# Two chained transformer models on one core: the order of the items in the second model's first attention

**Profile.** The page is one execution under the profiler, slowest core; times in us unless marked ns, Lnnn a source line. Parts: engine busy times, 40 slices in busy tenths (PEclk is TensorE's granted clock), DMA queues, the critical chain, the costliest instruction groups (busy, mean ns, idle before and its releaser), DMA issues.

```text
span 3162.7 us, 42332 instructions
## 1 busy us (share of the span) xinstructions
PE 2924.1 (92%) x16421; PEld 2448.6 (77%) x16421; DVE 1099.9 (35%) x1747; ACT 679.9 (21%) x1316; POOL 1256.1 (40%) x531
## 2 busy tenths in 40 slices
PE   8998899999998999699998888999989999888798
PEld 7977678689776885688887677888878888776796
DVE  2831753238328431300232263200340013525337
ACT  3432211134312111200113142200130001313101
POOL 4810000057100000466655403566646666652586
PEclk9999999999999999899999978999999999999899
DMA  6554442445455323422222202222222222230343
GB/s 224 182 188 185 186 160 81 160 166 184 188 188 206 127 94 133 143 97 93 93 93 94 80 1 68 86 96 103 93 80 106 93 93 100 96 110 28 133 173 133
DMA packets 68295, 390.27 MB, mean 123 GB/s; under 512 B 19169, under 2 KB 20801, under 8 KB 21953
## 3 DMA queue, kind: packets, MB, share of 16 engines
q1 hardware_dynamic: 66320, 379.19, 33.3%
q10 hardware_dynamic: 1840, 9.18, 0.8%
HBM read 387.25 MB, written 1.10 MB: 123 GB/s over the span
## 4 chain that ended last, share of the span: by engine, by line
issue 30%; POOL 10%; POOLq 10%; PE 4%; DMA 3%; DVE 1%; ACT 1%; SPq 1%; DVEq 0%; ACTq 0%
POOL m_ws L1652 9%; POOLq L1651 7%; DMA m_ring<-in_panels 3%; POOLq L1664 1%; PE m_bank L1780 1%; POOL m_ws L1670 1%; POOLq L1669 1%; SPq L1609 1%; PE m_bank L1947 0%; PE m_bank L1696 0%; DVE m_ws L2268 0%; PE m_bank L1697 0%; PE m_bank L1698 0%; PE m_bank L1925 0%; PE m_bank L1912 0%
## 5 line engine op out<-in xcount | busy, mean ns | idle before, releaser
L1696 PE MATMUL m_bank<-m_aT,m_ws 128*128 128x512 f32 (+1 forms) x1792 | 632.0, 353 | 39.8 <-DVE m_aT_low L2236 17.2
L1697 PE MATMUL m_bank<-m_aT_low,m_ws 128*128 128x512 f32 (+1 forms) x1792 | 629.1, 351 | 0.0
L1698 PE MATMUL m_bank<-m_aT,m_ws 128*128 128x512 f32 (+1 forms) x1792 | 628.1, 351 | 0.0
L1652 POOL TENSOR_TENSOR m_ws<-m_ring,m_ws 128x2048 fp32r<-128x2048 f32 x127 | 593.4, 4672 | 18.7
L345 POOL TENSOR_TENSOR m_ws<-m_ring,m_ws 128x2048 fp32r<-128x2048 f32 x48 | 220.6, 4607 | 581.4 <-ACT m_ws L817 581.4
L1780 PE MATMUL m_bank<-m_ws,m_hs 128*128 128x512 f32 x1848 | 422.5, 390 | 4.2 <-POOL m_ws L1670 1.5
L1696 PEld LDWEIGHTS m_bank<-m_aT,m_ws 128*128 128x128 f32 x1792 | 345.2, 193 | 88.0 <-issue 36.8
L1780 PEld LDWEIGHTS m_bank<-m_ws,m_hs 128*128 128x128 f32 x1848 | 346.2, 188 | 79.9 <-issue 7.6
L1697 PEld LDWEIGHTS m_bank<-m_aT_low,m_ws 128*128 128x128 f32 x1792 | 345.3, 193 | 42.3
L1698 PEld LDWEIGHTS m_bank<-m_aT,m_ws 128*128 128x128 f32 x1792 | 345.0, 192 | 42.5
L1663 POOL TENSOR_TENSOR m_small<-m_small 128x1 f32<-128x1 f32 x158 | 33.6, 213 | 777.1 <-PE m_bank L1698 403.0
(11 more groups left out here) (356 smaller groups left out, 3904.0 us busy)
## 6 DMA issues: line engine op xcount, KB each, us to landing
m_ring<-in_panels SPq DMA_DIRECT2D x352, 1024.0 KB, 4.9
m_rows<-m_gg_dram ACTq DMA_DIRECT2D x6, 1024.0 KB, 4.8
m_bias<-in_rpb SPq DMA_DIRECT2D x48, 64.0 KB, 2.7
m_hT<-in_ln_rows ACTq DMA_DIRECT2D x2, 1024.0 KB, 6.4
m_con<-in_con SPq DMA_DIRECT2D x1, 1536.0 KB, 11.4
memT_ctx<-in_memT SPq DMA_DIRECT2D x1, 1024.0 KB, 5.8
x_tok<-in_x SPq DMA_DIRECT2D x1, 1024.0 KB, 14.4
memT_ctx<-in_ctx SPq DMA_DIRECT2D x1, 1024.0 KB, 7.0
```

The lines of the kernel that those rows point to most:

```text
L1652: nc.gpsimd.tensor_tensor(ws[:, p, 1, :], ring[:, p, :], ws[:, p, 0, :].bitcast(F32), ALU.subtract)\
L1696: mm(out, w, a, start=start, stop=False)
L1697: mm(out, w, a_low, start=False, stop=False)
L1698: return mm(out, w_low, a, start=False, stop=stop)
```

**Timings so far.**

- Time, median of 3 (lowest to highest): 3164.36 us (3160.9 to 3170.42)
- Profiled execution: own time / span: 3164.87 us / 3162.7 us
- Mean granted TensorE clock: 0.958
- PE busy: 2924.1 us (92%)
- DVE busy: 1099.9 us (35%)
- ACT busy: 679.9 us (21%)
- POOL busy: 1256.1 us (40%)
- First attention of the second model, first scores to last normalisation: 1804.11 to 1914.4 us of the span

**Reference program.**

```python
o_a = neighbourhood_attention(aq, ak, av, akc, avc, na_rpb)      # main tokens, 512 keys with masks
o_b = window_gqa_attention(bq, bk, bv, bkc, bvc, swa_sink)       # main tokens, 512 keys, sink in the softmax
o = jnp.concatenate([o_a, o_b, fourier_mix(fu)], axis=-1) @ w_out
x = x + gt * rms_norm(o, g_post[1])
if ctx_out:                                                      # first layer only
    oc = jnp.concatenate([context_attention(aqc, akc, avc),      # context tokens, 256 keys
                          context_attention(bqc, bkc, bvc, swa_sink),
                          fourier_mix(fuc)], axis=-1) @ w_out
```

**Modification.** The items of the first layer are listed in another order: for main tile 0 and context tile 2, and then for main tile 1 and context tile 3, the head pairs run through, with the main item and the context item in turn. The second layer's list stays as it was. All engines read the same list, and no instruction is added or taken away.

```diff
-        ITEMS = [(l, i, g) for l in range(DEPTH) for i in range(4 if l < DEPTH - 1 else 2) for g in range(6)]
+        ITEMS = [(l, i, g) for l in range(DEPTH) for i0 in range(NT) for g in range(6)
+                 for i in ((i0, i0 + NT) if l < DEPTH - 1 else (i0,))]
```

**Predicted.** TensorE's clock was taken to decide: 10.5 pairs of 8.25 us plus 6 (93 us) at full clock, 11.4 us plus 9 (129 us) at half; mixed, near 9.6 us a pair, stage 105 to 108 us, hence 3168 us, range 3153 to 3186.

**Effect.** About level: a run takes 0.45% more time than it did.

The changed kernel is slower by 0.45%: its median is 3171.65 us (3161.52 to 3185.87, 20 runs) against 3159.43 us before (3136.9 to 3170.42, 20 runs); the ratio is 1.0045, 95% interval 1.0029 to 1.0061. Its profiled execution took 3163.17 us (span 3161.0 us), near the low end of its runs, with a mean granted clock of 0.961.

A forecast was written before the change was run, and what follows sets the result against it.

The forecast's parts named there:

- TensorE's clock decides: First layer's attention stage: 10 us less than before at full clock, 26 us more at half clock.
- A pair takes 8.25 us at full clock: Main plus context item in the stage: the main items' loop of 9.4 us shrinks to 8.25 us; stage 93 us.
- A pair takes 11.4 us at half clock, bound by TensorE: Main plus context item: TensorE's work, 1.98 + 1.68 + 3.52 and up to 4.26 us, limits the pair; stage 129 us.
- The clock falls at the wait between short scores and a main item's transposes: In each pair, short scores and then a wait for a main item's exponentials were expected to make TensorE's clock fall.
- long scores bring it back: The long scores in each pair should return the clock to full, leaving about half the time at either level.
- The mean pair of 9.6 us: Stage with about half the time at either clock: near 9.6 us a pair, 105 to 108 us in all.
- The end of the stage: Time added to 10.5 pairs in the stage: 6 us at full clock, 9 us at half clock.
- the clock up throughout: Strongest way to the other side: full clock through the whole stage, 93 us, kernel about 3154 us.

The follow-up runs named there:

- third trace: Changed kernel run again without edit, a single run at another time: 3179.46 us against a median of 3157.55 us for the kernel before; stage 125.4 us.
- second trace: New order: changed kernel again without edit, 3170.94 us, ratio 1.0047, stage 118.5 us. Old order: kernel before again without edit, 3152.71 us, stage 110.4 us.
- first trace: New order: the changed kernel's profiled execution, 3163.17 us, stage 118.9 us. Old order: the kernel before, without edit, stage 110.3 us.

**Why the prediction came out, and which step of it failed.**

The forecast was 3168 us, a range of 3153 to 3186, and the largest chance, 0.48, on a change within 0.3%; measured were 3171.65 us and 0.45% slower. The time lies in the range and its direction was right. That the two times are so close is in part luck: 3168 us was 3.6 us above the 3164.36 us that I had for the kernel before from three runs, and over 20 runs that kernel took 3159.43 us, so the change cost 12.2 us, over three times what I forecast. The reason I gave, that TensorE's clock decides, was only half right.

**The main cause.** With the clock held at 2.4 GHz by extra matmuls in TensorE's idle time, the stage takes 100.7 us in the new order and 91.3 us in the old one: the new order is 9.4 us longer at the same clock, and its kernel takes 10.3 us more (3151.13 against 3140.82 us). The extra matmuls are not the cause of this: in the new order they end before the copy that TensorE waits for anyway, and in the old one, where they do fill the context items, they can, apart from the clock, only have made it longer. Without them the clock is at half for about half of the stage in either order (0.74 on average in a trace of each), and that adds nearly the same to both: 19.0 us to the old order (110.3), 18 us to the new one in two of three traces (118.9 and 118.5; 125.4 in the third). The difference between the orders as they are, 8 to 15 us, is thus mostly that of the order; what exceeds it, in the third trace, is clock.

**Why the order costs 9.4 us.** Items two apart form a chain, by their score buffers and by the order in which TensorE takes its work: scores, maxima, exponentials, ScalarE's copy of the other item's transposes, transposes, the other item's product, and the scores of the item after next. In the old order two main items close such a round in 9.3 us (4.66 an item), and two context items at full clock in at most 5.1 (2.54 an item): 7.2 us for one of each. In the new order all main items are in one chain and all context items in the other, and the pipeline goes at the pace of the slower: 8.0 to 8.4 us a pair. The short chain of the context items gains nothing. With the clock held up, moving ScalarE's copy of a context item's transposes (0.37 us) ahead of the main item's exponentials, and so out of the main items' chain, took 0.29 us off each pair (8.37 to 8.08 us, 7.97 to 7.68), which shows that this chain sets the pace.

**The steps, one by one.**

- A pair takes 8.25 us at full clock: right. With extra matmuls to hold the clock it was 7.97 or 8.37 us, 8.17 on average; a pair without them took 8.26 us, its last product already slowed by a fall.
- A pair takes 11.4 us at half clock, bound by TensorE: right in kind, a little high. It was 11.0 us, TensorE without a gap; the context item in it, put at up to 4.26 us, takes 3.80.
- The clock falls at the wait between short scores and a main item's transposes, and long scores bring it back, so about half of the time at either level: right in its outcome, and for the falls. The mean clock of 0.74, 0.76 and 0.70 over the stage in the three traces gives 52, 48 and 60% at half. The length of a wait alone does not tell whether a fall comes: one came behind a wait of 1.16 us (third trace), none behind one of 2.10 us (second trace). That long scores bring the clock back is not shown: in five pairs in a row of the third trace it rose during the product behind them (2.59, 2.37, 2.33, 2.23 and 2.08 us in place of 3.52), but in the first trace it stayed at half through the long scores at 1888.23 and 1899.25 us. The Trainium skill, page "TensorE: Matmul & The Clock Gate", section "A second HAM failure mode: psum-queue depth-cycling", tells of a kernel in which short idle times between groups of matmuls make the clock swing between its levels; the traces of the new order agree (1.00, 0.79 and 0.50 in three stretches of 4 us in a row, 1.00 again at 1860).
- The mean pair of 9.6 us: right. Ten pairs took 96.8 us in the first trace (1802.43 to 1899.25), 9.68 each; 9.63 in the second and 10.13 in the third.
- The end of the stage, 12.3 us behind the last long scores (half a pair and 7.5): mis-sized. It took 14.7, 13.5 and 16.3 us; I took the mean of the two levels, and in the first trace all but the last 3 us or so of it ran at half clock. With the ten pairs this makes the stage behind the scores of item 2 take 110 to 118 us (the pairs of the third trace alone add 5 us), where 105 to 108 was the forecast.
- "So the clock decides" whether the new order gains or loses: as an explanation, this is the step that failed. I compared the new order at either clock with the old order as it was, which had its own 19 us of clock in it. As a forecast of times that held: with the clock up throughout I expected a stage 10 us shorter than before and 3154 us, and with extra matmuls to hold it the stage took 100.7 us against 110.3 and the kernel 3151.13 us. But it made an order that is 9.4 us longer at equal clock look 10 us shorter; the old order with the same help took 3140.82 us.

**What stays open.** By medians the change costs 12 to 14 us, and the stages of the three traces are 10.5 us longer on average (120.9 against 110.4). From the end of the stage to the end of the span, 1247.1, 1252.8 and 1255.4 us were measured in the new order, and 1248.3 and 1247.7 in the old. One place in which they differ is the second layer's attention, whose code is the same; there, 950 to 1000 us behind the stage's end, the granted clock was 1.00 in the old order and 0.86 in the second trace of the new (engines' busy times, first the old order's trace, then the new order's second trace):

```profile
2864.44:2914.44 50.00, 40.78 (x260) 32.79 (x260) 23.25 (x71) 18.34 (x64) 9.81 (x6) 1.00 0.05 15
```

```profile
2872.72:2922.72 50.00, 42.03 (x240) 34.23 (x236) 23.10 (x69) 17.96 (x60) 5.76 (x3) 0.86 0.00 1
```

In the first trace of the new order it was 1.00. It was 0.86 in the third, and also in the three kernels with extra matmuls, the old order's among them, where the part behind the stage took 1251.2 to 1251.6 us. So the new order is not needed for it; whether the change makes it more frequent was not tried.

**What to carry to other kernels.**

Before two kinds of work are interleaved to fill each other's waits, find the chain that leads from one item to the next that uses the same buffer: with two buffers and two kinds in turn, each kind gets a chain of its own, and the slower one sets the pace for both. Then compare at the same clock: the profile before may hold a stage at half clock, which makes any rearrangement of it look promising, while keeping TensorE busy in its waits can be the better remedy (here 16 us, 0.5%, for 21 extra matmuls that compute nothing of use). Where a clock comes and goes from one execution to the next, judge by the stage in several traces and by medians of many runs.

**What the runs showed of the hardware.**

- A busy TensorE can stay at half clock. In the context items of the old order it was busy 15.00 of 15 us, with 64- and 128-column matmuls and short scores, and the granted clock stayed at 0.50 for some 50 us; it came back near the end of the output projection's 24 transposes (a mean of 0.56 from 1917.0 to 1919.6 us in the first trace, 1.00 behind it). At full clock the same items with one extra matmul each took 2.54 us in place of 3.80, and the clock stayed at 1.00.
- Nearly the same context items thus kept either level once they had it. In both traces of the old order the clock fell twice: behind the first wait of the stage (3.82 us), from which it came back within some 5 us, and at the passage from main to context items (a wait of 1.50 us), from which it came back only behind the stage. Whether extra matmuls at the passage alone would do was not tried, since the start and each context item had some too.
